# Scores and row sums of the mLSTM history as three rounded products each, in an encoder step on eight cores

**Profiler page.** How to read it: one execution, slowest core, us unless ns; L and a number is a source line. 1 busy time by engine, 2 the same in 40 slices (tenths; PEclk the granted TensorE clock), 3 DMA queues, 4 the chain that set the end, 5 groups by cost and what they waited for, 6 DMA issues and landing times.

```text
span 653.3 us, 10412 instructions; the slowest of 8 cores (647.4 to 653.3 us)
## 1 busy us (share of the span) xinstructions
PE 632.3 (97%) x4312; PEld 558.6 (86%) x4312; DVE 257.7 (39%) x712; ACT 117.2 (18%) x282; POOL 33.1 (5%) x60
## 2 busy tenths in 40 slices
PE   5999999999999999999999999999999999999994
PEld 4789999999954444499997889999999899999994
DVE  2454354048938899703053421111111522232003
ACT  3102221130450000121126340000002400001000
POOL 2100000000001200000000000000001200000001
PEclk9799999999999999999999998999999999999998
DMA  8988587348980000009965374689887788888700
GB/s 235 323 284 267 179 290 236 106 127 269 144 250 2 0 0 2 0 1 285 357 196 161 104 249 130 190 271 281 288 271 267 220 268 268 271 277 264 232 1 36
DMA packets 39183, 124.17 MB, mean 190 GB/s; under 512 B 9272, under 2 KB 9912, under 8 KB 38624
## 3 DMA queue, kind: packets, MB, share of 16 engines
q1 hardware_dynamic: 39136, 123.51, 60.4%
HBM read 121.21 MB, written 2.28 MB: 189 GB/s over the span
## 4 chain that ended last, share of the span: by engine, by line
PE 93%; DVE 2%; ACT 2%; DMA 1%; POOL 1%; issue 0%; SPq 0%; DVEq 0%; ACTq 0%
PE PS L475 45%; PE PS L607 7%; PE PS L619 7%; PE PS L878 7%; PE PS L498 4%; PE PS L489 4%; PE PS L651 2%; PE PS L560 2%; PE PS L592 2%; PE PS L631 2%; PE PS L663 2%; DMA x_in<-in_x_chunks 1%; PE PS L813 1%; DVE sq_sum L1229 1%; PE PS L789 1%; POOL x_res L1208 1%
## 5 line engine op out<-in xcount | busy, mean ns | idle before, releaser
L475 PE MATMUL PS<-A_own,w_raw 128*128 128x144 f32 (+1 forms) x1152 | 158.8, 296 | 0.0
L475 PEld LDWEIGHTS PS<-A_own,w_raw 128*128 128x128 f32 x1152 | 152.3, 192 | 2.2 <-issue 1.9
L475 PE MATMUL PS<-f_op,w_raw 128*128 128x144 f32 x704 | 88.0, 287 | 0.0
L475 PEld LDWEIGHTS PS<-f_op,w_raw 128*128 128x128 f32 x704 | 86.7, 190 | 1.1 <-ACT f_op L1127 0.9
L1401 DVE SCALAR_TENSOR_TENSOR c_out<-ext,taps,c_out 128x174 f32<-128x174 f32 x240 | 80.5, 412 | 0.0
L607 PE MATMUL PS<-q_X,A_hist 128*128 128x512 f32 x112 | 48.6, 594 | 0.7 <-ACT q_X L975 0.7
L619 PE MATMUL PS<-P_X,w_raw 128*128 128x512 f32 x112 | 48.2, 592 | 0.0
L619 PEld LDWEIGHTS PS<-P_X,w_raw 128*128 128x128 f32 x112 | 21.3, 190 | 26.8 <-issue 26.8
L607 PEld LDWEIGHTS PS<-q_X,A_hist 128*128 128x128 f32 x112 | 21.1, 190 | 26.7 <-issue 25.8
L878 PE MATMUL PS<-G_op,w_raw 128*128 128x144 f32 x352 | 43.3, 286 | 0.0
L878 PEld LDWEIGHTS PS<-G_op,w_raw 128*128 128x128 f32 x352 | 43.2, 190 | 0.0
(11 more groups left out here) (241 smaller groups left out, 675.5 us busy)
## 6 DMA issues: line engine op xcount, KB each, us to landing
w_raw<-in_weights SPq DMA_DIRECT2D x202, 512.0 KB, 5.1
x_in<-in_x_chunks SPq DMA_DIRECT2D x10, 512.0 KB, 6.1
w_raw<-in_x_rows SPq DMA_DIRECT2D x8, 512.0 KB, 5.6
C_S<-in_state_c SPq DMA_DIRECT2D x1, 1028.0 KB, 14.0
out_state_s<-C_S SPq DMA_DIRECT2D x1, 1028.0 KB, 4.6
cache_kT<-in_cache_k SPq DMA_DIRECT2D x1, 1024.0 KB, 11.0
cache_v<-in_cache_v SPq DMA_DIRECT2D x1, 1024.0 KB, 9.1
w_raw<-in_state_keys SPq DMA_DIRECT2D x2, 512.0 KB, 4.7
```

The source lines that it names most:

```text
L475: last = nc.tensor.matmul(out_tile(out_no(u), width), raw(u)[:, k], moving(k), start=k == 0, stop=k == KT - 1)
```

**Old kernel.**

- time, three runs: 653.95, 676.77, 681.77 us (median 676.77)
- profiled execution, its own time: 655.11 us
- its span, slowest core: 653.3 us (cores: 647.4 to 653.3)
- mean granted TensorE clock of the cores: 0.986 to 0.996
- TensorE busy: 632.3 us (97%)
- VectorE busy: 257.7 us (39%)
- ScalarE busy: 117.2 us (18%)
- GpSimd busy: 33.1 us (5%)
- chain that ended last: TensorE 93%, VectorE 2%, ScalarE 2%, DMA 1%
- HBM read: 121.21 MB

**Reference program.**

```python
s = jnp.einsum('bhjd,bhsd->bhjs', q, k) * jnp.exp(d - m_row[..., None])
...
num = w_inter[..., None] * jnp.einsum('bhjd,bhed->bhje', q, c) + jnp.einsum('bhjs,bhse->bhje', s, v)
den = w_inter * jnp.einsum('bhjd,bhd->bhj', q, n) + jnp.sum(s, axis=-1)
...
c, conv_buf = causal_dwconv(u, conv_buf, conv_w, conv_b)
y_cv = jax.nn.silu(layer_norm(c, ln_g, ln_b))
```

**Change tried.**

`q_X`, the history tiles, `P_X` and the scaled history rows are each split into a high part (a copy to float32r, made by ScalarE) and a low part (the difference, made by VectorE). Scores and row sums become three products of float32r operands each: high with high, high with low, low with high. The state rows are accumulated per tile between the scores, in packed PSUM banks; the sum of `P_X` moves from GpSimd to VectorE; the taps of the convolution and the two sums of its LayerNorm are placed elsewhere. The ring has 11 slots in place of 15, a second ring of the same addresses holds the low rows, and some loads are issued at other units.

```diff
-RAW = 15
+RAW = 11
...
+        s_ring = ExitStack()
+        w_raw = sb("w_raw", [P, RAW, KT, P], F32, s_ring)
+        s_ring.close()
+        s_ring = ExitStack()
+        w_low = sb("w_low", [P, RAW, KT, P], F32R, s_ring)
+        s_ring.close()
+        sb("w_room", [P, RAW, KT, P])
         PS = ctx.enter_context(nc.psum_tensor("PS", [P, 8, 512], F32))
         A_own = sb("A_own", [P, KT, NCOL])
         s_hist = ExitStack()
         A_hist = sb("A_hist", [P, KT, HIST], F32, s_hist)
-        q_X = sb("q_X", [P, KT, H, P], F32, s_hist)
+        q_hi = sb("q_hi", [P, KT, H, P], F32R, s_hist)
         s_hist.close()
+        s_R = ExitStack()
+        R_hi = sb("R_hi", [P, KT, HIST], F32R, s_R)
+        U_X = sb("U_X", [P, KT, H, P], F32, s_R)
+        s_R.close()
...
-        U_X = sb("U_X", [P, KT, H, P], F32, s_U)
+        P_hi = sb("P_hi", [P, HT, H, P], F32R, s_U)
...
+        s_pl = ExitStack()
+        P_lo = sb("P_lo", [P, HT, H, P], F32R, s_pl)
+        s_pl.close()
...
+        s_t = ExitStack()
+        x_hi, x_lo = sb("x_hi", [P, 2, KT, P], F32R, s_t), sb("x_lo", [P, 2, KT, P], F32R, s_t)
+        s_t.close()
...
-                for j in chunk_at(u, 12):
+                for j in chunk_at(u, RAW - 3):
...
-                if u == GLU0 + 20:
+                if u == Q0 + RAW - 11:
                     sp.dma_start(w_state_in[:], a["state_values"]).then_inc(state_w_loaded, 16)
-                if u == GLU0 + 29:
+                if u == Q0 + RAW - 1:
                     sp.wait_ge(n_scl, HT + 2)
                     sp.dma_start(r_keep[:], a["keep"]).then_inc(keep_loaded, 16)
                 if u == RO0 + 6:
...
-                if u == XQ0 + 8:
-                    sp.wait_ge(w_used, V0)
+                if u == XQ0 + 10:
+                    sp.wait_ge(inter_done, H)
                     sp.dma_start(C_S[:], a["state_c"]).then_inc(state_loaded, 16)
-                if u == XQ0 + 9:
+                if u == XQ0 + 11:
                     sp.dma_start(cache_kT[:], a["cache_k"]).then_inc(cache_loaded, 16)
-                if u == XQ0 + 11:
+                if u == XQ0 + 13:
...
-                pe.wait_ge(qx_read, KT)
+                pe.wait_ge(q_low, KT)
...
-                        pe.wait_ge(qx_read, i - 3)
+                        pe.wait_ge(q_low, i - 3)
...
             def hist_scores(t):
                 if t == 0:
-                    pe.wait_ge(qx_read, KT)
+                    pe.wait_ge(q_low, KT)
                     wait_evicted(pe, out_no(WK0 - 1))
                 if t > 1:
                     pe.wait_ge(p_done, t - 1)
+                pe.wait_ge(x_low, t + 1)
                 for k in range(KT):
-                    last = nc.tensor.matmul(PS[:, t % 2, :], A_hist[:, k, P * t:P * (t + 1)], q_X[:, k].rearrange("p h c -> p (h c)"),
-                                            start=k == 0, stop=k == KT - 1)
+                    for i, (x, q) in enumerate(((x_hi, q_hi), (x_hi, q_lo), (x_lo, q_hi))):
+                        last = nc.tensor.matmul(PS[:, t % 2, :], x[:, t % 2, k], q[:, k].rearrange("p h c -> p (h c)"),
+                                                start=k == 0 and i == 0, stop=k == KT - 1 and i == 2)
                 last.then_inc(sx_done, 1)
             def hist_rows(k):
-                if k >= 4:
-                    pe.wait_ge(u_read, k - 3)
+                if k >= 2:
+                    pe.wait_ge(u_read, k - 1)
                 for t in range(HT):
                     if k == 0:
-                        pe.wait_ge(row_scaled, t + 1)
-                        pe.wait_ge(p_done, t + 1)
-                    last = nc.tensor.matmul(PS[:, 2 + k % 4, :], raw(RO0 + t)[:, k], P_X[:, t].rearrange("p h c -> p (h c)"),
-                                            start=t == 0, stop=t == HT - 1)
-                last.then_inc(u_done, 1)
-
-            def state_rows(k):
-
-                if k == 0:
-                    pe.wait_ge(row_scaled, HT + 1)
-                    pe.wait_ge(v_weighed, 1)
-                if k >= 2:
-                    pe.wait_ge(y_read, k - 1)
-                for t in range(HT + 1):
-                    last = nc.tensor.matmul(PS[:, 6 + k % 2, 0:V1], raw(RO0 + t)[:, k], v_all[:, t], start=t == 0, stop=t == HT)
+                        pe.wait_ge(row_low, t + 1)
+                        pe.wait_ge(p_low, t + 1)
+                    R_lo = w_low[:, raw_slot(RO0 + 1 + t)]
+                    for i, (x, p) in enumerate(((R_hi[:, k, P * t:P * (t + 1)], P_hi), (R_hi[:, k, P * t:P * (t + 1)], P_lo), (R_lo[:, k], P_hi))):
+                        last = nc.tensor.matmul(PS[:, 2 + k % 2, :], x, p[:, t].rearrange("p h c -> p (h c)"),
+                                                start=t == 0 and i == 0, stop=t == HT - 1 and i == 2)
                     if k == KT - 1:
                         last.then_inc(w_used, 1)
                 if k < KT - 1:
-                    last.then_inc(y_mm, 1)
+                    last.then_inc(u_done, 1)
+            def y_tile(k):
+                return PS[:, 5 + k // 3, V1 * (k % 3):V1 * (k % 3 + 1)]
+            def state_rows(r):
+                if r == 0:
+                    pe.wait_ge(v_weighed, 1)
+                pe.wait_ge(row_scaled, r + 1)
+                for k in range(KT):
+                    last = nc.tensor.matmul(y_tile(k), raw(RO0 + r)[:, k], v_all[:, r - 1 if r else HT], start=r == 0 and k % 3 == 0, stop=r == HT and k in (2, 5, 7))
+                last.then_inc(*((y_mm, 1) if r else (w_used, 1)))
...
-                pe.wait_ge(y_read, KT)
-                nc.tensor.matmul(PS[:, 6, 0:C_LEN], mean_mat[:], stat[:, 0:C_LEN], start=True, stop=True).then_inc(ln_mm, 1)
+                pe.wait_ge(y_read, 1)
+                nc.tensor.matmul(PS[:, 5, 0:C_LEN], mean_mat[:], stat[:, 0:C_LEN], start=True, stop=True).then_inc(ln_mm, 1)
...
                 hist_scores(t)
                 if t == 0:
                     row_turns()
+                if t == 1:
+                    state_rows(0)
+                if t > 0:
+                    state_rows(t)
+            state_rows(HT)
             for k in range(KT):
                 hist_rows(k)
-            for k in range(KT):
-                state_rows(k)
             for h in range(H):
                 head_values(h)
-                if h == 0:
-                    row_mean(1)
                 if h == 1:
                     decays(0)
                     decays(1)
-                if h == 3:
-                    row_mean(2)
                 hist_values(h)
...
+                    pe.wait_ge(ln_std, 1)
                     pe.wait_ge(at_v, 1)
                 else:
                     wait_evicted(pe, out_no(V0 + KT - 1, 1))
-                    pe.wait_ge(ln_std, 1)
+                    pe.wait_ge(y_read, 1)
...
-            beside = {0: [(scores, 0), (scores, 1)], 1: [(turns, 0)], 2: [(attend, 0, 0)], 3: [(attend, 0, 1)],
+            beside = {0: [(scores, 0), (scores, 1), (row_mean, 1)], 1: [(turns, 0)], 2: [(attend, 0, 0)], 3: [(attend, 0, 1), (row_mean, 2)],
...
+            def tile_high(t):
+                if t == 0:
+                    act.wait_ge(n_scl, HT + 2)
+                if t > 1:
+                    act.wait_ge(sx_done, t - 1)
+                nc.scalar.copy(x_hi[:, t % 2], A_hist[:, :, P * t:P * (t + 1)]).then_inc(x_high, 1)
+            def row_scale(r):
+                j = 3 + r if r else 2
+                wait_loaded(act, RO0 + r)
+                act.wait_ge(n_pow, j + 1)
+                x = raw(RO0 + r).rearrange("p k c -> p (k c)")
+                nc.scalar.activation(x, x, ACT.Copy, scale=x_pow[:, j:j + 1]).then_inc(row_scaled, 1)
             soft_exp()
             soft_ln()
+            tile_high(0)
+            tile_high(1)
             weights()
             for i in range(2 * H):
                     act.wait_ge(w_used, WK0 + 2 * h + 2)
                 else:
                     act.wait_ge(qx_done, h + 1)
-                nc.scalar.copy(q_X[:, 4 * b:4 * b + 4, h], PS[:, 4 + i % 4, :].rearrange("p (k c) -> p k c", k=4)).then_inc(qx_read, 1)
-
-            for t in range(HT + 1):
-                j = 4 + t if t < HT else 2
-                wait_loaded(act, RO0 + t)
-                act.wait_ge(n_pow, j + 1)
-                x = raw(RO0 + t).rearrange("p k c -> p (k c)")
-                nc.scalar.activation(x, x, ACT.Copy, scale=x_pow[:, j:j + 1]).then_inc(row_scaled, 1)
-
+                nc.scalar.copy(q_hi[:, 4 * b:4 * b + 4, h], PS[:, 4 + i % 4, :].rearrange("p (k c) -> p k c", k=4)).then_inc(qx_read, 1)
+            row_scale(0)
+            for t in range(HT):
+                row_scale(t + 1)
+                if t + 2 < HT:
+                    tile_high(t + 2)
+                act.wait_ge(p_done, t + 1)
+                nc.scalar.copy(P_hi[:, t], P_X[:, t]).then_inc(p_high, 1)
+                act.wait_ge(x_low, t + 1)
+                act.wait_ge(row_scaled, t + 2)
```

(109 more changed lines are left out.)

**Forecast.** TensorE was taken to bound the kernel where the change acts, with 93% of the chain of waits. 654.0 - 24 (products) + 4 (exposed VectorE work, turned queries, layer norm waits) = 634 us, range 625 to 655.

**Effect.** The kernel now needs 2.5% less time.

The changed kernel takes 637.98 us (median of four runs, 637.52 to 660.91; the kernel before 665.36, 652.74 to 681.77). The ratio of undisturbed runs is 0.9753, with a 95% interval of 0.9723 to 0.9783: 16 us less.

A forecast was written before the change was run, and what follows sets the result against it.

The forecast's parts named there:

- 24 us off three rounded products in place of one full product: Scores and row sums on TensorE: 112 x (0.868 - 0.65) = 24 us removed, all on the path.
- 4 us given back: Added to the time: about 2 us exposed VectorE work, 0.7 us for turned queries, 1 to 2 us of layer norm waits.
- the time of one rounded product: Scores and row sums: a rounded product takes a quarter of the full one's time, 0.217 us, its weight load hidden.
- Exposed work of VectorE: First tile and last low rows of the scores leave about 2 us exposed ahead of the row sums.
- 6.7 us of VectorE against 7.0 us of TensorE per tile: Per tile of the scores: VectorE's element work and TensorE's products with state rows are nearly even.
- The turned queries: Ahead of the scores: turned queries now wait for VectorE as well, 0.7 us more.
- The LayerNorm among the attention steps: Gated attention: the layer norm's two sums now fall among its steps, 1 to 2 us of new waits.
- The ring of 11 slots: Loads: 11 slots still cover over 20 us, at 16 passes of 0.138 us a unit.
- The way to the other side: Rounded products at half the full time, 0.43 us: stages grow 48 us, to about 705; slower by over 2% had 0.12.

**Why the prediction was right in its direction and too high in its gain.**

**The forecast** was 634 us for a kernel of 654.0, from 24 us off three rounded products in place of one full product, and 4 us given back. Measured were 638 us, a ratio of 0.975 (0.972 to 0.978), 16 us less.

**The main cause.** TensorE sets the pace of the two stages, and three rounded products of 512 columns take it 0.70 us where the full product took 0.858 us. From the first score to the first product of the values, 112.7 us became 95.2 us. With one full product put back in place of the three, and every copy, subtraction, moved tap and the shorter ring kept, that stretch was 112.7 us again: the whole 17.5 us go with the form of the products. With a fourth rounded product it was 120.3 us, so TensorE had no slack to hide one.

The Trainium skill's page "FP8 and Floating Point Precision", section "TensorE Precision Notes", says that true float32 makes four passes through the array, high and low parts in all four combinations. The traces agree in the time, though they record two passes for a full product: it took 0.858 us and a bfloat16 product of the same 512 columns 0.216 us, 3.97 times less. By that page alone, three of four passes would save a quarter of the products' 96 us, an estimate of 24 us.

**The step that was mis-sized: the time of one rounded product.** The prediction took a quarter of the full product, 0.217 us. Records in the changed kernel are 0.233 us apart, 0.016 us more in each of 336, 5.5 us in all. The full product was put too high as well: dividing its busy time gave 0.868 us, the spacing of its records gives 0.858, 1.1 us in 112 products. The forecast's 112 x (0.868 - 0.65) = 24.4 us thereby becomes 17.8, and 0.4 us of this is lost to a wait told below, which leaves the 17.5 measured to 0.1. The switches between state rows and rounded products cost nothing beyond this: the second record after a switch comes 0.32 us behind the first and not 0.233, but the first comes only 0.03 us behind the last state row, whose records are 0.112 apart.

Why a rounded product takes 0.233 us was narrowed down and not found. It is not the weight load and hardly a fixed cost: with each product split in two of 256 columns the records were 0.119 us apart, so 0.445 ns a column and 0.005 us fixed, where half a pass of the full product has 0.417 ns a column. With the parts kept as bfloat16 they were 0.216 us apart and the stretch fell from 95.2 to 89.5 us. Columns of float32r products stream some 7% slower than a quarter of a full product's. Why they do, and whether it is the weights or the moving operand, stays open.

The page "TensorE: Matmul & The Clock Gate" of the Trainium skill, section "Part 2: What happens when you issue a matmul", has the throughput of a stream of products as one column a cycle. At the full granted clock, 2.4 GHz, that is an estimate of 0.213 us for 512 columns. The bfloat16 products agree within 0.003 us; the float32r products, at 0.233 us, do not, and here the measurement decides.

**Exposed work of VectorE: forecast about 2 us ahead of the row sums; none was measured there, and 0.4 us just behind their start.** The forecast of 6.7 us of VectorE against 7.0 us of TensorE per tile was near: in the changed kernel a tile takes TensorE 7.4 us (0.2325 us x 24 and the state rows), and VectorE waited for it, 4.9 us over five tiles. The subtraction of 1024 columns took 1.22 us, where 1.2 was assumed. TensorE showed no wait from the first score to the start of the first row sum. Inside that sum its weight load waited 0.56 us for the last low row, and the products lost 0.4 us. VectorE had run seven taps of the convolution, 2.3 us, ahead of its last two subtractions; whether placing them behind would end the wait was not run.

**The turned queries: 0.7 us more, as forecast.** TensorE's wait ahead of the first score was 0.7 us for ScalarE's copy and is 1.4 us for VectorE's subtraction behind it.

**The LayerNorm among the attention steps: forecast 1 to 2 us, measured 1.1.** The stretch from the first product of the values to the convolution's branch went from 92.1 to 93.2 us, with new waits of 0.45 and 0.29 us for VectorE. With two of the LayerNorm's steps placed behind the attention's, both waits went and one of 1.2 us for the LayerNorm's sum came, and the stretch was 93.5 us: two orders are coupled there, TensorE's and VectorE's, and moving one shifts the wait.

**The ring of 11 slots: no cost, as forecast.** The kernel before with its ring cut to 11 slots kept all three stretches to 0.1 us.

**The sum.** 17.5 - 0.7 - 1.1 = 15.7 us. The 17.5 hold the 0.4 us of waiting for VectorE. So two misses had opposite signs: the products gave 17.9 us and not 24, and all that was given back is 2.2 us and not 4. That the time came out within 4 us of the forecast is in part luck, for these two misses partly cancelled. The further way to the measured ratio is within the cores' draw of the granted clock: a core loses 0, 1.7 or 3.3 us there, and the slowest core sets the time.

**The way to the other side** was rounded products at half the full product's time, 0.43 us each. It did not happen: at 0.233 us they are far nearer the quarter. The margin is thin all the same, for at 0.286 us (0.858 / 3) three would have gained nothing, and four at 0.231 us cost 7.6 us more than one full product.

**What to carry to other kernels.**

Where TensorE runs without gaps, a float32 product of wide columns can be made of three float32r ones, without the low-by-low part, for 0.70/0.858 of its time, if other engines have room for the splitting; take the time of one part from the spacing of its records and not by dividing the old product, since the gain is only the difference of two large terms. Cut both traces at the same landmarks of the bounding engine and compare stretches: they repeat to 0.1 us from core to core even where whole times scatter. Before a small wait is chased by reordering one engine, look at what the other engine's order demands next.

**What the runs showed of the hardware that was not expected.**

Records 0.233 us apart for 512 float32r columns, 0.119 us for 256, and 0.216 us for 512 bfloat16 columns, at the full granted clock. The two formats' weight loads differ too: 190 ns long for float32r, 100 ns for bfloat16, hidden in both. In the run with 256 columns the float32r loads, 190 ns long, were recorded 0.118 us apart, so the records of the loads overlap each other too. A second surprise is the granted clock: on some cores it fell to half not in an idle stretch but with TensorE recorded as busy throughout, during 32 passes of only 16 columns or up to 0.9 us behind them, and stayed there for different lengths; it cost those cores 1.7 or 3.3 us. Other cores ran the same passes at the full clock, and no run shows what decides it.
